# Start addresses of matmul operands in SBUF, chosen by stage and by kind of product, in a one-core decoder layer

## The diff under test

Nothing is computed differently and no instruction is added or dropped. The starts of the operands inside their tiles move, by stage. Offsets in the code are in elements of 4 bytes.

- Low activations of the projects (`xn_lo`): before 16, 8, 32, 48 elements for the tiles 0-3, 4-7, 8-11, 12-15 in every stage; after 32 for all tiles in feed-forward 1, and 0 in the later stages.
- Low hidden tiles (`hid_lo`): before 16, 16, 8, 8; after 32 in feed-forward 1, and 16 elsewhere.
- Slots of the weights: before 1024 elements apart, after 1088. Low weights (`w_lo`): before no offset; after 8 elements in the projects of convolution, merge and feed-forward 2, but 48 in chunks 4 to 15 of each convolution turn; none in feed-forward 1, pooling and the spreads.

```diff
-XH_SHIFT, XL_SHIFT = (0, 0, 0, 0), (16, 8, 32, 48)
-HH_SHIFT, HL_SHIFT = (0, 0, 0, 0), (16, 16, 8, 8)
+XH_SHIFT = ((0, 0, 0, 0), (0, 0, 0, 0), (0, 0, 0, 0))
+XL_SHIFT = ((32, 32, 32, 32), (0, 0, 0, 0), (0, 0, 0, 0))
+HH_SHIFT = 5 * ((0, 0, 0, 0),)
+HL_SHIFT = ((32, 32, 32, 32),) + 4 * ((16, 16, 16, 16),)
...
-SLOT = CHUNK
-WH_SHIFT, WL_SHIFT = (0, 0, 0, 0), (0, 0, 0, 0)
+SLOT = CHUNK + 64
...
+W_SPREAD = 8 * ((0, 0),)
+W_FFN1 = 16 * ((0, 0),) + W_SPREAD
+W_POOL = POOL_CHUNKS * ((0, 0),)
+W_CONV = 4 * ((0, 8),) + 12 * ((0, 48),) + 8 * ((0, 8),) + W_SPREAD
+W_MIX = 16 * ((0, 8),) + W_SPREAD
+W_FFN2 = 16 * ((0, 8),) + W_SPREAD
+
+
+def w_place(n):
+
+    if n < N_POOL:
+        return W_FFN1[(n - N_FFN1) % FFN_CHUNKS]
+    if n < N_CONV:
+        return W_POOL[n - N_POOL]
+    if n < N_MIX:
+        return W_CONV[(n - N_CONV) % CONV_CHUNKS]
+    if n < N_FFN2:
+        return W_MIX[(n - N_MIX) % MIX_CHUNKS]
+    return W_FFN2[(n - N_FFN2) % FFN_CHUNKS]
+
+
+def stage_of(n):
+    return sum(n >= first for first in (N_POOL, N_CONV, N_MIX, N_FFN2))
...
+        def x_lo(norm, k):
+            at = k * ROW + XL_SHIFT[norm][k // 4]
+            return xn_lo[:, at + first_of(norm):at + T]
...
+        def g_lo(stage, t, width):
+            at = t * ROW + HL_SHIFT[stage][t]
             return hid_lo[:, at:at + width]
...
+        def slot_hi(n, first=0, last=CHUNK):
+
+            at = n % SLOTS * SLOT + w_place(n)[0]
             return w_hi[:, at + first:at + last]
 
-        def slot_lo(slot, first=0, last=CHUNK):
-            at = slot * SLOT + WL_SHIFT[slot]
+        def slot_lo(n, first=0, last=CHUNK):
+            at = n % SLOTS * SLOT + w_place(n)[1]
             return w_lo[:, at + first:at + last]
...
+            def x_of(n, half, k, first_token):
+
+                norm = (0, 1, 1, 1, 2)[stage_of(n)]
+                return half(norm, k)[:, first_token - first_of(norm):]
```

More of the change, by code:

```diff
@@ L195, in build, with x_hi, g_hi @@
         bank = [ctx.enter_context(nc.psum_tensor(f"bank{b}", [P, 512], F32)) for b in range(8)]
[L197 to L207, removed]
+        def x_hi(norm, k):
+            at = k * ROW + XH_SHIFT[norm][k // 4]
+            return xn_hi[:, at + first_of(norm):at + T]
+        def x_lo(norm, k):
+            at = k * ROW + XL_SHIFT[norm][k // 4]
+            return xn_lo[:, at + first_of(norm):at + T]
+        def g_hi(stage, t, width):
+            at = t * ROW + HH_SHIFT[stage][t]
             return hid_hi[:, at:at + width]
-        def g_lo(t, width):
-            at = t * ROW + HL_SHIFT[t]
+        def g_lo(stage, t, width):
+            at = t * ROW + HL_SHIFT[stage][t]
             return hid_lo[:, at:at + width]
-        def slot_hi(slot, first=0, last=CHUNK):
-            at = slot * SLOT + WH_SHIFT[slot]
+        def slot_hi(n, first=0, last=CHUNK):
+            at = n % SLOTS * SLOT + w_place(n)[0]
             return w_hi[:, at + first:at + last]
-        def slot_lo(slot, first=0, last=CHUNK):
-            at = slot * SLOT + WL_SHIFT[slot]
+        def slot_lo(n, first=0, last=CHUNK):
+            at = n % SLOTS * SLOT + w_place(n)[1]
             return w_lo[:, at + first:at + last]
@@ L404, in _, with three_passes @@
             LOW, HIGH = (0, 1, 2, 3), (4, 5, 6, 7)
[L406 to L409, removed]
+            def three_passes(out, n, col, hi, lo, start, stop):
+                pe.matmul(out, slot_hi(n, col, col + P), hi, start=start, stop=False)
+                pe.matmul(out, slot_hi(n, col, col + P), lo, start=False, stop=False)
+                return pe.matmul(out, slot_lo(n, col, col + P), hi, start=False, stop=stop)
+            def x_of(n, half, k, first_token):
+                norm = (0, 1, 1, 1, 2)[stage_of(n)]
+                return half(norm, k)[:, first_token - first_of(norm):]
             def project(n, banks, first_token, norm=None, between=None):
@@ L424, in project @@
                             col = kk * 256 + t * P
-                            last = three_passes(bank[b][:, 0:T - first_token], (n + c) % SLOTS,
-                                                col, x_hi(k, first_token), x_lo(k, first_token),
+                            last = three_passes(bank[b][:, 0:T - first_token], n + c, col,
+                                                x_of(n, x_hi, k, first_token), x_of(n, x_lo, k, first_token),
                                                 k == 0, k == KD - 1)
@@ L440, in spread @@
                         col = kk * 512 + m * P
-                        ins = three_passes(bank[b][:, 0:width], n % SLOTS, col, g_hi(k, width), g_lo(k, width),
+                        ins = three_passes(bank[b][:, 0:width], n, col, g_hi(stage_of(n), k, width),
+                                           g_lo(stage_of(n), k, width),
                                            first and kk == 0, last and kk == 1)
@@ L669, in split @@
                 act.wait_ge(used, ch.count(n + 1))
-                act.activation(slot_hi(n % SLOTS), raw[:, n % RAW, :], ACT.Copy).then_inc(hi_done, 1)
+                act.activation(slot_hi(n), raw[:, n % RAW, :], ACT.Copy).then_inc(hi_done, 1)
             def chunk_used(n):
@@ L696, in stage, with hid_split @@
                     body(n0 + loops * chunks, chunks, last_work)
-            def hid_split(tiles, width, src=None):
+            def hid_split(n, tiles, width, src=None):
                 for t in tiles:
@@ L703, in hid_split @@
                     x = ta[:, t, 0:width] if src is None else src[:, t % 2, 0:width]
-                    act.activation(g_hi(t, width), x, ACT.Copy).then_inc(hid_hi_done, 1)
+                    act.activation(g_hi(stage_of(n), t, width), x, ACT.Copy).then_inc(hid_hi_done, 1)
             def square(norm, k):
@@ L713, in hi_of_tile @@
             def hi_of_tile(norm, gain, k):
-                act.activation(x_hi(k, first_of(norm)), h[:, k, first_of(norm):T], ACT.Copy,
+                act.activation(x_hi(norm, k), h[:, k, first_of(norm):T], ACT.Copy,
                                scale=vecs[:, gain + k:gain + k + 1]).then_inc(xt_hi, 1)
@@ L777, in ffn @@
                     PROJ - 1: sigmoids(ta, tb, (0, 1), width),
-                    2 * PROJ - 1: lambda n: hid_split((0, 1), width),
+                    2 * PROJ - 1: lambda n: hid_split(n, (0, 1), width),
                     3 * PROJ - 1: sigmoids(ta, tb, (2, 3), width),
-                    4 * PROJ - 1: lambda n: hid_split((2, 3), width),
+                    4 * PROJ - 1: lambda n: hid_split(n, (2, 3), width),
                 }
@@ L822, in split_pooled @@
                     b = POOL_SPLITS[j]
-                    hid_split((2 * (b % 2), 2 * (b % 2) + 1), LIVE, sums[pool_source(b)])
+                    hid_split(N_POOL, (2 * (b % 2), 2 * (b % 2) + 1), LIVE, sums[pool_source(b)])
             act.wait_ge(past_done, 3)
@@ L864, in conv_work @@
                     4 * PROJ + 1: keep_tails((2, 3)),
-                    5 * PROJ - 1: lambda n: hid_split((0, 1), LIVE),
-                    6 * PROJ - 1: lambda n: hid_split((2, 3), LIVE),
+                    5 * PROJ - 1: lambda n: hid_split(n, (0, 1), LIVE),
+                    6 * PROJ - 1: lambda n: hid_split(n, (2, 3), LIVE),
                 }
@@ L872, in work @@
                     sigmoids(tb, tb, tiles, LIVE)(n)
-                    hid_split(tiles, LIVE)
+                    hid_split(n, tiles, LIVE)
                 return work
@@ L924, in split @@
                 dve.wait_ge(hi_done, ch.count(n + 1))
-                dve.tensor_tensor(slot_lo(n % SLOTS), raw[:, n % RAW, :],
-                                  slot_hi(n % SLOTS).bitcast(F32), ALU.subtract).then_inc(lo_done, 1)
+                dve.tensor_tensor(slot_lo(n), raw[:, n % RAW, :],
+                                  slot_hi(n).bitcast(F32), ALU.subtract).then_inc(lo_done, 1)
             def chunk_used(n):
@@ L970, in hid_split @@
                     x = ta[:, t, 0:width] if src is None else src[:, t % 2, 0:width]
-                    dve.tensor_tensor(g_lo(t, width), x, g_hi(t, width).bitcast(F32),
+                    dve.tensor_tensor(g_lo(stage_of(n), t, width), x, g_hi(stage_of(n), t, width).bitcast(F32),
                                       ALU.subtract).then_inc(hid_lo_done, 1)
@@ L977, in lo_of_tile @@
                 dve.wait_ge(xt_hi, KD * norm + k + 1)
-                dve.scalar_tensor_tensor(out=x_lo(k, first_of(norm)), in0=h[:, k, first_of(norm):T],
+                dve.scalar_tensor_tensor(out=x_lo(norm, k), in0=h[:, k, first_of(norm):T],
                                          scalar=vecs[:, gain + k:gain + k + 1],
-                                         in1=x_hi(k, first_of(norm)).bitcast(F32),
+                                         in1=x_hi(norm, k).bitcast(F32),
                                          op0=ALU.mult, op1=ALU.subtract).then_inc(xn_done, 1)
@@ L1085, in work @@
                                               ALU.mult).then_inc(hid_done, 1)
```

(2 more changed lines are left out.)

## The computation

```python
def _swiglu(x, wg, wu, wd):
    return (jax.nn.silu(x @ wg) * (x @ wu)) @ wd
...
    h = x + 0.5 * _swiglu(_rmsnorm(x, norm_ffn1), w1g, w1u, w1d)   # 2048 -> 5632 -> 2048
    u = _rmsnorm(h, norm_mix)
    proj = u @ w_in
    b_gate, c_gate, v, z_pool, g_conv, g_pool = jnp.split(proj, SPLITS, axis=-1)
    conv_y, conv_state = _short_conv(c_gate * v, conv_buf, conv_w)
    y_conv = (b_gate * conv_y) @ w_conv_out
    pooled, pool_state = _multiscale_pool(z_pool, pool_buf, pos)
    y_pool = jnp.einsum('blgc,gcd->blgd', pooled, w_pool_group).reshape(b, L, D_MODEL) * pool_scale
    merged = jax.nn.sigmoid(g_conv) * y_conv + jax.nn.sigmoid(g_pool) * y_pool
    h = h + merged @ w_o
    h = h + 0.5 * _swiglu(_rmsnorm(h, norm_ffn2), w2g, w2u, w2d)
```

## Baseline

| | before |
|---|---|
| median of three runs | 2799.03 us (2798.94 to 2799.34) |
| the profiled execution: its own time, its span | 2799.0 us, 2797.2 us |
| PE busy | 2780.8 us (99%), 18725 matmuls |
| DVE busy, ACT busy | 1537.5 us (55%), 1052.3 us (38%) |
| chain that ended last | PE 98%, ACT 1% |
| granted TensorE clock, mean | 0.999 of full |
| DMA, mean | 147 GB/s |

### One profiled run, no edit

How to read it: one execution, slowest core, us unless ns; L and a number is a source line. 1 busy time by engine, 2 the same in 40 slices (tenths; PEclk the granted TensorE clock), 3 DMA queues, 4 the chain that set the end, 5 groups by cost and what they waited for, 6 DMA issues and landing times.

```text
span 2797.2 us, 47809 instructions
## 1 busy us (share of the span) xinstructions
PE 2780.8 (99%) x18725; PEld 2777.2 (99%) x18725; DVE 1537.5 (55%) x2166; ACT 1052.3 (38%) x1283; POOL 12.3 (0%) x22
## 2 busy tenths in 40 slices
PE   8999999999999999999999999999999999999998
PEld 8999999999999999999999999999999999999998
DVE  6555455554555585555555555575555555555555
ACT  5333333333333453333333334363333333333334
POOL 0000000000000000000000000000000000000000
PEclk9999999999999999999999999999999999999999
DMA  6444444444444444444445444454444444444443
GB/s 196 151 143 142 139 146 142 142 142 142 142 143 143 141 137 151 151 149 141 157 138 158 151 150 142 150 158 151 151 150 150 150 150 150 150 150 150 150 150 105
DMA packets 347876, 412.27 MB, mean 147 GB/s; under 512 B 13039, under 2 KB 283503, under 8 KB 347446
## 3 DMA queue, kind: packets, MB, share of 16 engines
q1 hardware_dynamic: 347264, 410.24, 46.4%
q0 software_dynamic: 560, 1.32, 0.2%
HBM read 408.42 MB, written 3.32 MB: 147 GB/s over the span
## 4 chain that ended last, share of the span: by engine, by line
PE 98%; ACT 1%; DVE 0%; issue 0%; DMA 0%; SPq 0%; ACTq 0%; DVEq 0%
PE bank L408 33%; PE bank L409 33%; PE bank L407 32%; DMA acc<-in_x_sample 0%; ACT tb L710 0%; ACT w_hi L670 0%; PE bank L654 0%; SPq L312 0%; DVE w_lo L925 0%; DVE tok L997 0%; DVE xn_lo L978 0%; ACT h L729 0%; DVE h L1094 0%; PE bank L628 0%; PE bank L474 0%
## 5 line engine op out<-in xcount | busy, mean ns | idle before, releaser
L925 DVE TENSOR_TENSOR w_lo<-raw,w_hi 128x1024 fp32r<-128x1024 f32 x772 | 944.0, 1226 | 1037.7 <-ACT w_hi L670 1036.7
L670 ACT ACTIVATE w_hi<-raw 128x1024 fp32r<-128x1024 f32 x772 | 815.0, 1058 | 1341.6 <-PE bank L409 1340.4
L407 PE MATMUL bank<-xn_hi,w_hi 128*128 128x320 f32 (+2 forms) x4224 | 1314.1, 311 | 2.7 <-DVE xn_lo L978 2.7
L409 PE MATMUL bank<-xn_hi,w_lo 128*128 128x320 f32 (+2 forms) x4224 | 1316.3, 312 | 0.0
L408 PE MATMUL bank<-xn_lo,w_hi 128*128 128x320 f32 (+2 forms) x4224 | 1312.0, 311 | 0.0
L407 PEld LDWEIGHTS bank<-xn_hi,w_hi 128*128 128x128 f32 x4224 | 793.6, 188 | 3.1 <-issue 3.1
L408 PEld LDWEIGHTS bank<-xn_lo,w_hi 128*128 128x128 f32 x4224 | 793.7, 188 | 0.0
L409 PEld LDWEIGHTS bank<-xn_hi,w_lo 128*128 128x128 f32 x4224 | 792.7, 188 | 0.0
L408 PE MATMUL bank<-hid_lo,w_hi 128*128 128x320 f32 (+1 forms) x1952 | 608.2, 312 | 0.0
L409 PE MATMUL bank<-hid_hi,w_lo 128*128 128x320 f32 (+1 forms) x1952 | 606.5, 311 | 0.0
L407 PE MATMUL bank<-hid_hi,w_hi 128*128 128x320 f32 (+1 forms) x1952 | 600.0, 307 | 0.3 <-issue 0.3
(11 more groups left out here) (109 smaller groups left out, 489.1 us busy)
## 6 DMA issues: line engine op xcount, KB each, us to landing
raw<-in_w_ffn_gate SPq DMA_DIRECT2D x176, 512.0 KB, 3.5
raw<-in_w_ffn_up SPq DMA_DIRECT2D x176, 512.0 KB, 3.5
raw<-in_w_ffn_down SPq DMA_DIRECT2D x176, 512.0 KB, 3.6
raw<-in_w_in SPq DMA_DIRECT2D x176, 512.0 KB, 3.5
raw<-in_w_conv_out SPq DMA_DIRECT2D x32, 512.0 KB, 3.8
raw<-in_w_o SPq DMA_DIRECT2D x32, 512.0 KB, 3.7
raw<-in_w_pool_group SPq DMA_DIRECT2D x4, 512.0 KB, 4.0
out<-acc SPq DMA_DIRECT2D x8, 256.0 KB, 3.0
```

Source lines behind the costliest of these rows:

```text
L407: pe.matmul(out, slot_hi(slot, col, col + P), hi, start=start, stop=False)
L409: return pe.matmul(out, slot_lo(slot, col, col + P), hi, start=False, stop=stop)
L670: act.activation(slot_hi(n % SLOTS), raw[:, n % RAW, :], ACT.Copy).then_inc(hi_done, 1)
L925: dve.tensor_tensor(slot_lo(n % SLOTS), raw[:, n % RAW, :], slot_hi(n % SLOTS).bitcast(F32), ALU.subtract).then_inc(lo_done, 1)
```

## Forecast, written ahead of the run

The prediction took TensorE to bound the kernel, busy 99% of the span. It summed 14 us from feed-forward 1 and 7 us from later stages to 21 us off 2799, so 2778 us, range 2766 to 2796.

## Measured

Faster: a run takes 0.53% less time than it did.

| | before | after |
|---|---|---|
| median | 2799.03 us (2798.52 to 2800.07, 9 runs) | 2787.47 us (2772.60 to 2788.33, 9 runs) |
| ratio | | 0.9947, 95% interval 0.9934 to 0.9959 |
| profiled execution: time, span | 2799.0 us, 2797.2 us | 2787.73 us, 2785.9 us |
| PE busy | 2780.8 us | 2766.9 us |
| granted TensorE clock, mean | 0.999 | 0.999 |

The kernel became 0.5% faster by the means of the nine runs, which the ratio compares, and 0.4% by the medians (11.6 us). The nine times after the change form two groups: seven lie between 2786.69 and 2788.33 us, two at 2772.60 and 2773.61 us. The nine before lie within 1.6 us. The granted clock is the same in all of them, so the groups are not a matter of the clock; what they are is the subject of the experiments.

What follows compares the result with a forecast made beforehand.

Steps and rivals of the forecast that it cites:

- TensorE bounds, and pitch passes to the end nearly one for one: Whole kernel: TensorE busy 99% of the span, 98% of the chain of waits; matmul pitch changes the end nearly one for one.
- 14 us from the first feed-forward: Feed-forward 1: low activations and low hidden tiles at 32 save 8.6 us in projects and 5.7 us in spreads.
- forecast 8.6: Feed-forward 1 projects: 132 slower chunks, each about 0.065 us shorter with low activations at 32, save 8.6 us.
- forecast 5.7: Feed-forward 1 spreads: if low hidden tiles at 32 do the same, 88 chunks of 24 passes save 5.7 us.
- 7 us from the later stages: Convolution, merge and feed-forward 2 projects: low weights' new places save at most some 14 us; half counted, 7 us.
- the halving: Later stages' projects: no row showed the low weights' new places, so half of some 14 us was counted, 7 us.
- the cap: Later stages' projects: at most some 14 us over 8064 passes, if they reach the pitch of the feed-forward 2 spread.
- The strongest way to be slower: Later stages: low activations at 0 conflict, 20 us; wider slots undo feed-forward 1's gain: 2819 us; slower overall 0.08.

## Looking back

### Why the time fell by 11.6 us, and what the prediction had wrong

**The main cause.** A triple is the three passes over one 128x128 block of weights. In the convolution, the merge and the second feed-forward, a triple at 320 columns fell from 440 to 433.3 ns in the projects, because the low weights moved by 8 or 48 elements and, with them, the low activations went from four offsets to 0. Summed over the trace the projects gave 16.0 us: 8.7 in the second feed-forward, 3.2 in the merge and 4.1 in the convolution. Of the last, 2.5 us came at 322 columns, where a triple fell from 445 to 440 ns and stayed there with the low weights put back. The later spreads and the pooling gave back some 1.5 us, the first feed-forward 2.4 us in the profiled execution. With the low weights alone put back to 0, the kernel took 2806.8 us against 2787.5, and the projects ran at 440 ns again. With the low weights moved but all activations left at their old offsets it took 2802.15 us. Neither part does it alone; and with 8 in a quarter of the chunks of the merge and the second feed-forward, only that quarter ran at 433 ns.

**Right: TensorE bounds, and pitch passes to the end nearly one for one.** The prediction took TensorE's pitch as the price of the whole change. The sum of pitches fell by 12.1 us, the span by 11.3 and the median by 11.6, with the same instructions and the same clock (0.999).

**Wrong: 14 us from the first feed-forward.** The prediction read one chunk in four at 453 ns instead of 460, saw that its low activations lay 32 elements off, and gave every tile of the stage that price. The step that failed is that a place has a pitch of its own. The place at 32 holds at least two rhythms, 453.3 and 460 ns a triple, and keeps the one it is brought into. Before the change, that chunk came out of the chunk ahead of it, at 8, in every project, and ran in the short one. With all chunks at 32 the stage has one entry, after the last interruption some 10 us into the stage, and in seven of nine runs, by their times, it came out in the long rhythm for nearly all of its 2112 triples: 973.2 us in the profiled one, against 970.8 before. The test that shows it: with the first quarter of each project moved to 8 and nothing else, the remaining three quarters and the spreads ran at 453 ns in every turn, and the kernel took 2776.34 us (all four runs within 2 us), 11.1 us less than the changed kernel.

The price itself was a little high too. In the two runs near 2773 us the stage came out short by their times, 14 us below the long rhythm (2112 triples times 6.7 ns). But part of the stage was short before the change, so against the kernel before that is 11.5 us and not 14: 959.2 us in a profiled short execution with the same places, the projects 6.7 us less (forecast 8.6) and the spreads 4.8 (forecast 5.7). The forecast took the difference of a chunk as 0.065 us, from rows that are printed to 0.01 us; 8 triples times 6.7 ns are 0.053.

**Under-sized: 7 us from the later stages.** The prediction allowed 14 us at most and counted half, since no row showed the new places. The projects gave 16.0 us, so the halving cost 7 us of the forecast and the cap 2. The cap was low because the spread from which it was read began with two long triples (439 and 440 ns) behind the project, which put it at 144.8 ns a pass instead of the 144.4 at which it settles.

The forecast of 21 us off stayed within its range, at 11.6 measured, by two errors of opposite sign: 14 us that did not come and 9 us more than were counted. That part is luck.

**The strongest way to be slower did not happen.** It said that low activations at 0 would bring back 2.5 ns a pass in the later stages and that the wider slots would undo the first feed-forward. With activations and low weights both at 0 the projects took 440 ns, as long as before and not longer. With the wider slots and the old places the first feed-forward took 646.8 us in the projects and 323.9 in the spreads, exactly as before; and its places alone, with the old slots, gave two groups of times as well (ten runs near 2801.7 us, two near 2788.4).

**A carry-over that the prediction did not have.** The places of the later spreads hold two rhythms as well, 433 and 442 ns a triple. At unchanged places, the spreads of the second feed-forward ran at 433 ns in the changed kernel and at 442 in ten of eleven turns where the low weights of the projects were put back, which cost 5.5 us. The pitch of the project ahead does not decide this by itself: in the merge of the changed kernel, behind projects at 433 ns, three of four spreads went over from 433 to 442 ns after one long triple (455 to 467 ns). Part of a place's worth lies in how the stream comes into the stage behind it, and in its breaks.

**What stays open.** Why these places go with these rhythms is not shown. The trace has no record of how TensorE reads SBUF, and the runs separate places only by their outcome. No run tells low activations at 0 from another offset common to all tiles, or shows whether the wider slots are needed for the gain of the later projects: every kernel that had it had the wider slots. The short group of the changed kernel itself was not profiled; that it is the short rhythm rests on its distance of about 14.5 us and on the profile of a short execution with the same places in the first feed-forward.

### What to carry to other kernels

On a stream that TensorE alone bounds, read the distance between matmul starts by stage and by group of passes, not the busy share: 6.7 ns in a triple of 440 was most of the gain here, under 99% busy in both kernels. A place that is short in one row of a trace is not yet short everywhere: look at what ran ahead of it, and if the times of several runs split into groups at the same clock, look for the last interruption and for the rhythm after it. Where a place has two rhythms, a chunk at another place ahead of it (24 of a project's 96 matmuls here) can choose the short one on every pass of the loop: 2776.34 us here, without a second group, against 2787.47 us with one place for all.

### What the runs showed of the hardware

Steady stretches came in few lengths of a triple, in the mean: 433.3 and 440 ns at 320 columns, 453.3 and 460 ns at 336, and 466.7 ns for six triples of one chunk. At each width they lie 6.67 ns apart, which is sixteen periods at 2.4 GHz (the granted clock was 1.00 in these stretches). Not every pattern fits this: the long one of the spreads (444, 444, 438) has a mean of 442, and with the low weights alone moved, chunks at 320 columns ran at 436.6 and 442.5 ns.

In the first feed-forward a rhythm, once settled, lasted to the end of the stage (some 960 us), under DMA at 140 to 150 GB/s and with VectorE and ScalarE at work throughout. In the spreads of the merge one longer triple, 455 to 467 ns against 433, was followed by the other rhythm (442 ns) in three of four turns.

Moving only the low weights, which reach TensorE by weight loads alone, changed a triple from 440 to 433.3 ns. Its three passes did not shorten alike: in the second feed-forward the distances from one start to the next went from 146.7, 146.6 and 146.6 ns to 148.3, 143.3 and 141.7. The Trainium skill, page "TensorE: Matmul & The Clock Gate", section "Step-by-step: what each phase is for", says that TensorE has two independent read ports into SBUF and that loading the next weights takes no read bandwidth from the running matmul. No run here shows the ports; but the pitch of a busy stream did depend on where the weights lie, by 1.5%, so the pitch can't be reckoned as if weight loads were free of the rest, and the measurement decides.
